# Plain float32 products instead of three-way splits, and a transposed outer product, in a hybrid attention layer on 8 cores

### What is the reference?

```python
h = rms_norm(x, g_norm) * (1.0 + scale) + shift      # shift, scale, gate = split(silu(c) @ ada_w + ada_b)
qa, ka, va, ga, qb, kb, vb, gb, za, zm = split_columns(h @ w_in)
ya = swa_sink_attention(qa, ka, va, sinks) * silu(ga)            # window of two chunks of 64
log_alpha = log_sigmoid(za @ w_alpha + b_alpha) / 16
# gated linear attention: per chunk c
#   S_c = diag(prod alpha) S_{c-1} + sum_s (k_s * prod_{j>s} alpha_j) v_s^T ;  o_t = q_t^T S_{chunk(t)}
ob = gla_chunk_causal(qb, kb, vb, log_alpha)
yb = rms_norm(ob, g_head) * silu(gb)
merged = sigmoid(zm_a) * (ya @ w_br_a) + sigmoid(zm_b) * (yb @ w_br_b)
out = rms_norm(x + gate * (merged @ w_out), final_norm_g)
```

### What does the change do?

The splits go, with the tiles and the semaphores that carry them: every product is one matmul on float32 operands as they were loaded or computed. The outer product is accumulated transposed: the rows of x are the stationary operand and the 256 decayed keys the moving one, in eight matmuls instead of four, so that the sum needs no transposes. The freed SBUF goes to a weight ring of 16 quarters (8 before), to six blocks of columns (4 before) and to four pairs of keys (2 before). The squares of the first blocks' columns are added on VectorE ahead of a single matmul with ones, for six blocks instead of four. The gate's share of `ada_t` comes in two loads of 2 MB during the scan instead of eight of 512 KB after it, and the order of the scan's work changes: `decay_sums`, `za_transpose` and `decay_logits` run one pair further ahead of `outer`, and the core's own first products follow one pair earlier. The merge's last sum moves from GpSimd to VectorE.

```diff
-XT_RING, XR_RING = 4, 8
+XT_RING, XR_RING, KZ_RING = 6, 8, 4
-RING = 8
+RING = 16
-            def three(o, a_hi, a_lo, b_hi, b_lo, start, stop):
-                mm(o, a_hi, b_hi, start=start, stop=False)
-                mm(o, a_hi, b_lo, start=False, stop=False)
-                return mm(o, a_lo, b_hi, start=False, stop=stop)
...
             def keys(s):
-                    last = three(key_bank(s)[:, :KZ], cols_high_of(s)[:, k, :], cols_low_of(s)[:, k, :],
-                                 wkz_hi[:, k, :], wkz_lo[:, k, :], k == 0, k == KB - 1)
+                    last = mm(key_bank(s)[:, :KZ], cols_of(s)[:, k * P:(k + 1) * P], wkz[:, k, :], start=k == 0, stop=k == KB - 1)
...
             def column_sums(s):
-                for k in range(KB):
-                    last = mm(c_acc[:, s:s + 1], xr_raw[:, 4 + s % 2, k * P:(k + 1) * P], ones[:, 0:1], start=k == 0, stop=k == KB - 1)
+                mm(c_acc[:, s:s + 1], col_squares[:, s % 2, 0:P], ones[:, 0:1], start=True, stop=True).then_inc(cols_summed, 1)
...
             def decay_sums(p):
-                for part in parts:
-                    mm(c_acc[:], later_r[:], part, start=p == 0 and part is hi, stop=False, skip_group_check=True)
-                    last = mm(c_acc[:, 256:512], all_r[:], part[:, 0], start=False, stop=part is lo, skip_group_check=True)
+                mm(c_acc[:], later, part, start=p == 0, stop=False, skip_group_check=True)
+                mm(c_acc[:, 256:512], sixteenth[:], part[:, 0], start=False, stop=True, skip_group_check=True).then_inc(c_full, 1)
...
             def outer(s):
-                for hp in range(2):
-                    a = slice(hp * P, (hp + 1) * P)
-                    for half in range(2):
-                        b = slice(half * 512, (half + 1) * 512)
-                        o = g_acc[2 * hp + half][:]
-                        last = mm(o, kd_of(p)[:, i, a], rows_of(s)[:, b], start=s == 0, stop=s == PREFIX - 1)
+                for k in range(KB):
+                    last = mm(g_part(k), rows_of(s)[:, k * P:(k + 1) * P], kd_of(p)[:, i, :], start=s == 0, stop=s == PREFIX - 1,
+                              skip_group_check=True)
...
             def transposed(name, panel, c0, b, n, first, last_fill, ks=ALL, parts_ready=None):
-                            lambda o, k, wh, wl, st, sp_: three(o[:, :n], wh[:, cols], wl[:, cols], b_hi[:, k, -n:], b_lo[:, k, -n:], st, sp_),
+                            lambda o, k, wk, st, sp_: mm(o[:, :n], wk[:, cols], b[:, k, -n:], start=st, stop=sp_), parts_ready)
             def by_token(name, panel, a, t0, first, last_fill, c0=0, n=512, parts_ready=None):
-                            lambda o, k, wh, wl, st, sp_: three(o[:, :n], a_hi[:, k, rows], a_lo[:, k, rows], wh[:, cols], wl[:, cols], st, sp_),
+                            lambda o, k, wk, st, sp_: mm(o[:, :n], a[:, k, rows], wk[:, cols], start=st, stop=sp_), parts_ready)
...
-            def g_transpose(t):
-                        last = nc.tensor.transpose(ps_t[t % 2][:, dd * 256 + hp * P:dd * 256 + (hp + 1) * P],
-                                                   g_rows[:, hp, k * P:(k + 1) * P], ident)
...
             def scan_step(p, first, second):
                 first()
-                za_transpose(p - 1)
+                if p <= OWN:
+                    decay_sums(p - 1)
+                    za_transpose(p)
                 outer(2 * p - 4)
-                decay_logits(p - 1)
+                if p <= OWN:
+                    decay_logits(p)
                 second()
                 outer(2 * p - 3)
-                if p <= OWN:
-                    decay_sums(p - 1)
...
-            def w_low(q):
-                V.tensor_tensor(w_lo[:, r], w_raw[:, r], w_hi[:, r].bitcast(F32), ALU.subtract).then_inc(w_ready, 1)
-            def cols_low(s):
-                V.tensor_tensor(cols_low_of(s).rearrange("p k n -> p (k n)"), cols_raw_of(s),
-                                cols_high_of(s).rearrange("p k n -> p (k n)").bitcast(F32), ALU.subtract).then_inc(xt_ready, 1)
-            def w_high(q):
-                A(w_hi[:, q % RING], w_raw[:, q % RING], ACT.Copy).then_inc(w_hi_ready, 1)
-            def cols_high(s):
-                A(cols_high_of(s).rearrange("p k n -> p (k n)"), cols_raw_of(s), ACT.Copy).then_inc(xt_hi_ready, 1)
```

More of the change, by code:

```diff
@@ L51 @@
 QUARTERS = 4 * PANELS
-RING = 8
-LOW_RANK_AT = (0, 32, 64)
+RING = 16
 SUMMED_FROM = 3
[L55 to L60, removed]
+SCALE_TILES = ((0, 1), (2, 3), (4, 5), (6,), (7,))
+SHIFT_TILES = ((0,), (1, 2), (3, 4), (5, 6), (7,))
+GATE_TILES = ((0, 1, 2, 3), (4, 5, 6, 7))
+TABLES = dict(mod_b=24, norm_g=8, head_g=1, c=KB, ident=P, valid=BLOCKS, later=P, upto=P, suffix=P, chunks=2, dist=2 * WIN)
+TABLES_FIRST = 24 + 8 + 1 + KB + P + BLOCKS
 PIECES = ((0, 0, 512), (1, 0, 512), (0, 512, 512), (1, 512, 256), (1, 768, 256))
-EARLY_SPLITS = range(4)
-LATE_SPLITS = range(4, RING)
 ORDER = [("kz", s) for s in range(BLOCKS)]
@@ L73 @@
 ORDER += [("out", n) for n in range(len(PIECES))]
-SQUARE_ORDER = [4, 5, *range(PREFIX, BLOCKS), *range(KEY_LEAD, PREFIX)]
-RMS_FIRST = 4
-RMS_ORDER = [2, OWN, *range(KEY_LEAD // 2, OWN)]
+BY_COLUMN = (4, 2)
+SUMMED_BY_COLUMN = sum(BY_COLUMN)
+RMS_ORDER = [3, OWN, 4, 5, 6]
+SQUARE_ORDER = [2 * p + i for p in RMS_ORDER for i in range(2)]
 BLOCK_ORDER = [*range(PREFIX - 1, -1, -1), *range(BLOCKS - 1, PREFIX - 1, -1)]
@@ L284, in build @@
     S = {n: sem(n) for n in names}
[L285 to L297, removed]
@@ L298, in build @@
     acc_free = [sem(f"acc_free{i}") for i in range(2)]
[L299 to L301 removed]
+    scale_loaded = [sem(f"scale_loaded{i}") for i in range(len(SCALE_TILES))]
+    shift_loaded = [sem(f"shift_loaded{i}") for i in range(len(SHIFT_TILES))]
+    gate_loaded = [sem(f"gate_loaded{i}") for i in range(len(GATE_TILES))]
@@ L449, in _ @@
             sp.dma_start(wkz_raw[:], wkz_in).then_inc(wkz_loaded, 16)
-            ada(ada_scale, 1, scale_loaded, 2)
             cols(0)
-            ada(ada_scale, 1, scale_loaded, 3)
-            ada(ada_scale, 1, scale_loaded, 4)
+            scale(2)
             cols(1)
-            ada(ada_shift, 0, shift_loaded, 0)
+            scale(3)
+            scale(4)
             cols(2)
+            shift_part(0)
+            cols(3)
+            shift_part(1)
+            cols(4)
+            shift_part(2)
@@ L457, in _ @@
+            cols(5)
+            shift_part(3)
+            shift_part(4)
             sp.dma_start(sink8, sinks.partition_broadcast(P)).then_inc(consts_loaded, 16)
-            for at, n in zip(LOW_RANK_AT, (RANK + 1, RANK, RANK + 1)):
-                sp.dma_start(w_al_raw[at:at + n, :], w_alpha[0:n, :]).then_inc(consts_loaded, 16)
+            sp.dma_start(w_al[:], w_alpha).then_inc(consts_loaded, 16)
             sp.dma_start(tables[:, TABLES_FIRST:], tables_in[:, TABLES_FIRST:]).then_inc(consts_loaded, 16)
-            ada(ada_shift, 0, shift_loaded, 1)
@@ L462, in _ @@
-            cols(3)
-            ada(ada_shift, 0, shift_loaded, 2)
-            ada(ada_shift, 0, shift_loaded, 3)
-            ada(ada_shift, 0, shift_loaded, 4)
-            cols(4)
-            cols(5)
+            cols(6)
+            rows(6)
+            rows(7)
+            cols(7)
+            rows(0)
+            rows(1)
+            cols(8)
+            for s in (*range(PREFIX, BLOCKS), 2, 3):
+                rows(s)
+            cols(9)
             rows(4)
             rows(5)
-            cols(6)
@@ L471, in _ @@
-            rows(0)
-            cols(7)
-            rows(1)
-            for s in (*range(PREFIX, BLOCKS), 2, 3, 6, 7):
-                rows(s)
-            cols(8)
-            cols(9)
-            sp.wait_ge(xr_squared, 2 + TB)
-            sp.dma_start(h_raw[:], x_own).then_inc(xo_loaded, 16)
+            sp.wait_ge(xr_squared, SQUARE_ORDER.index(BLOCKS - 1) + 1)
+            sp.dma_start(h[:], x_own).then_inc(xo_loaded, 16)
             rows(8)
+            cols(10)
             rows(9)
-            for p in range(3, OWN):
-                for s in (2 * p + 4, 2 * p + 5):
-                    if s < BLOCKS:
-                        cols(s)
+            cols(11)
@@ L486, in _ @@
+            gate(0)
+            gate(1)
+            for p in range(5, PAIRS):
+                for s in (2 * p, 2 * p + 1):
                     if s < PREFIX:
                         rows(s)
-                for q in range(*{3: (0, 0), 4: (0, 0), 5: (0, 3), 6: (3, 6)}[p]):
+                    if s + 2 < BLOCKS:
+                        cols(s + 2)
+                for q in range(*{5: (0, 2), 6: (2, 8), 7: (8, 8)}[p]):
                     quarter(q)
-            for q in range(6, RING):
+            for q in range(8, RING):
@@ L558, in bank_free, with keys_first @@
                     pe.wait_ge(acc_free[f % 2], freed(ORDER[f - 2]))
+            def keys_first():
+                for k in range(KB):
+                    pe.wait_ge(wkz_ready, k + 1)
+                    for s in range(2):
```

(265 more changed lines are left out.)

593 lines of the change are left out of this document (171 added, 422 removed).

### Where does the old version spend its time?

One profiled execution on the slowest core, in us unless ns is written; L12 is line 12 of the kernel. 1 busy time (PEld: TensorE's weight loads), 2 busy tenths in 40 slices (PEclk: granted clock), 3 DMA queues, 4 the chain that ended last, 5 costly groups with the idle time before them and its releaser, 6 DMA issues.

```text
span 365.7 us, 5224 instructions; the slowest of 8 cores (355.5 to 365.7 us)
## 1 busy us (share of the span) xinstructions
PE 313.8 (86%) x2022; PEld 265.2 (73%) x2022; DVE 220.6 (60%) x463; ACT 170.5 (47%) x315; POOL 27.6 (8%) x29
## 2 busy tenths in 40 slices
PE   4039995989986979999699989899996979999992
PEld 3039995945753757667699878788995969999791
DVE  1687784563465678456157577628775661755845
ACT  2336318674374652546342846525624244643512
POOL 0000000000000000000000111100000000268121
PEclk9998999999998999999969999999998799999998
DMA  7999749985451480000424280067056869654303
GB/s 188 304 346 343 257 94 289 339 299 186 146 172 60 135 323 3 0 3 0 178 111 153 79 344 2 0 232 228 3 143 262 234 232 335 235 227 125 110 0 115
DMA packets 17276, 62.48 MB, mean 171 GB/s; under 512 B 1970, under 2 KB 2148, under 8 KB 16996
## 3 DMA queue, kind: packets, MB, share of 16 engines
q1 hardware_dynamic: 16692, 60.58, 48.8%
q10 hardware_dynamic: 560, 1.57, 1.4%
HBM read 61.10 MB, written 1.05 MB: 170 GB/s over the span
## 4 chain that ended last, share of the span: by engine, by line
PE 50%; DVE 17%; DMA 13%; ACT 12%; issue 3%; POOL 2%; SPq 1%; DVEq 0%; ACTq 0%; POOLq 0%
PE bank L550 11%; PE bank L551 11%; PE bank L552 11%; PE bank L658 10%; DMA w_raw<-in_w_panels 6%; DMA ada_scale<-in_ada_t 5%; DVE w_lo L1155 5%; ACT tmp L1494 2%; ACT w_hi L1517 2%; DMA xr_raw<-in_x_rows 2%; PE bank L587 1%; DVE xt_lo L1020 1%; DVE ada_scale L976 1%; DMA gate_b_tile<-in_ada_t 1%; POOL m_lo L529 1%
## 5 line engine op out<-in xcount | busy, mean ns | idle before, releaser
L1155 DVE TENSOR_TENSOR w_lo<-w_raw,w_hi 128x1024 fp32r<-128x1024 f32 x52 | 62.3, 1221 | 38.9 <-ACT w_hi L1517 38.5
L550 PE MATMUL bank<-h_hi,w_hi 128*128 128x256 f32 (+1 forms) x192 | 58.8, 306 | 6.1 <-DVE w_lo L1155 4.4
L1517 ACT ACTIVATE w_hi<-w_raw 128x1024 fp32r<-128x1024 f32 x52 | 53.3, 1052 | 21.8 <-DMA w_raw<-in_w_panels 21.7
L551 PE MATMUL bank<-h_lo,w_hi 128*128 128x256 f32 (+1 forms) x192 | 56.7, 296 | 0.0
L552 PE MATMUL bank<-h_hi,w_lo 128*128 128x256 f32 (+1 forms) x192 | 56.6, 295 | 0.0
L550 PE MATMUL bank<-wkz_hi,xt_hi 128*128 128x272 f32 x96 | 31.2, 325 | 18.4 <-DVE xt_lo L1020 18.3
L550 PEld LDWEIGHTS bank<-h_hi,w_hi 128*128 128x128 f32 x192 | 38.7, 202 | 7.7 <-DVE w_lo L1155 5.2
L551 PEld LDWEIGHTS bank<-h_lo,w_hi 128*128 128x128 f32 x192 | 38.8, 202 | 0.3 <-issue 0.2
L552 PEld LDWEIGHTS bank<-h_hi,w_lo 128*128 128x128 f32 x192 | 38.6, 201 | 0.0
L550 PEld LDWEIGHTS bank<-wkz_hi,xt_hi 128*128 128x128 f32 x96 | 20.2, 210 | 20.1 <-DVE xt_lo L1020 16.1
L658 PE MATMUL bank<-xr_raw,kd 128*128 128x512 f32 x64 | 28.7, 593 | 2.1 <-DVE kd L1126 2.1
(11 more groups left out here) (250 smaller groups left out, 678.1 us busy)
## 6 DMA issues: line engine op xcount, KB each, us to landing
w_raw<-in_w_panels SPq DMA_DIRECT2D x52, 512.0 KB, 6.1
xt_raw<-in_x_cols SPq DMA_DIRECT2D x12, 512.0 KB, 12.2
xr_raw<-in_x_rows SPq DMA_DIRECT2D x12, 512.0 KB, 6.1
ada_shift<-in_ada_t SPq DMA_DIRECT2D x3, 1024.0 KB, 13.4
ada_scale<-in_ada_t SPq DMA_DIRECT2D x2, 1024.0 KB, 13.8
xt_raw_more<-in_x_cols SPq DMA_DIRECT2D x4, 512.0 KB, 7.0
gate_a_tile<-in_ada_t SPq DMA_DIRECT2D x4, 512.0 KB, 5.3
gate_b_tile<-in_ada_t SPq DMA_DIRECT2D x4, 512.0 KB, 6.3
```

Source lines behind the costliest of these rows:

```text
L550: mm(o, a_hi, b_hi, start=start, stop=False)
L551: mm(o, a_hi, b_lo, start=False, stop=False)
L1155: V.tensor_tensor(w_lo[:, r], w_raw[:, r], w_hi[:, r].bitcast(F32), ALU.subtract).then_inc(w_ready, 1)
L1517: A(w_hi[:, q % RING], w_raw[:, q % RING], ACT.Copy).then_inc(w_hi_ready, 1)
```

### How fast was the old version?

| | before |
|---|---|
| time, median of 3 runs | 369.37 us (369.26 to 394.94) |
| time of the profiled execution | 367.54 us, its span 365.7 us |
| TensorE matmuls, busy | 313.8 us, 86% of the span, 2022 records |
| TensorE weight loads, busy | 265.2 us, 73% |
| VectorE, busy | 220.6 us, 60% |
| ScalarE, busy | 170.5 us, 47% |
| GpSimd, busy | 27.6 us, 8% |
| chain that ended last | TensorE 50%, VectorE 17%, DMA 13%, ScalarE 12% |
| moved from HBM | 61.10 MB read, 170 GB/s over the span |

### What was predicted before the run?

The prediction took TensorE as the limit, busy for 313.8 of 365.7 us. It added about 55 us of TensorE work and took off 24 us of waits: 369 + 55 - 24 = 400 us, between 384 and 418.

### What happened to the run time?

The kernel now needs 5.7% more time.

The changed kernel takes 389.62 us (median of 4 runs, 388.65 to 391.02); the kernel before, run beside it, takes 369.31 us. The ratio is 1.057 with a 95% interval of 1.0511 to 1.0629: slower by 20.3 us. The ratio leaves out one slow execution of the kernel before, of 394.94 us. The profiled execution took 390.23 us, its span is 388.4 us.

What follows compares the result with a forecast made beforehand.

Steps and rivals of the forecast that it cites:

- fourth pass: TensorE's products: four passes of plain float32 replace three matmuls, about 0.45 us against 0.36 for 256 columns.
- 24 us of TensorE's idle time: TensorE's waits on splits, to be won back: 18.3 us before the keys, 3.6 before the first wide products, some elsewhere.
- a wait on the split columns: TensorE before the keys' products: a wait of 18.3 us, counted as won back.
- the price of a step: Plain product of 256 columns on TensorE: about 0.45 us, from the outer product's 64 records in 28.7 us.
- the own products: The core's own products on TensorE: 436 steps, +0.09 us each, +39 us.
- the keys: The keys' products on TensorE: 128 steps of 272 columns, +0.1 us each, +13 us.
- decay sums and logits: Decay sums and logits on TensorE, also going to plain float32: an estimate of +12 us.
- The column sums: Column sums on TensorE: their 64 records, 7.4 us, nearly vanish.
- the transposes: Transposes of the state on TensorE: about 2 us saved.
- The way to 372 us: Whole kernel: only the own products' growth remains beside the waits won, about 372 us; within 2% was given 8%.
- the front: Kernel's front, TensorE idle some 33 us: in the 372 us case it absorbs the keys' and decay's extra passes.
- the wider weight ring: Weight loads: in the 372 us case the wider ring closes the later gaps; no separate size given.

### Why was the prediction right, and where its terms were off?

**The direction and the main mechanism were right.** The prediction said that a step of 256 columns goes from three passes to four on an engine that is already the limit. The main cause of the measured 20.3 us is this fourth pass. In the changed kernel, with these products made of three float32r matmuls on a stand-in tile that all of them read in place of the real operands, the time was 349.63 us, and with one plain float32 product on the same tile 389.64 us: 40.0 us for the pass, everything else being equal.

The Trainium skill, "FP8 and Floating Point Precision", section TensorE Precision Notes, says that true float32 takes four passes through the array, high and low parts of both operands crossed. The trace of the changed kernel agrees: at the full granted clock, 2.4 GHz, a plain product of 256 columns takes 0.431 us, which is 4.04 clock cycles for a column; one float32r matmul, with a start every 0.12 us, takes 1.13 cycles for a column.

**The rest of the change is a gain, about 18 us.** Without splits, with the new order, the wider ring and the transposed sum, but with three matmuls in each of those products, the kernel took 349.63 us where the kernel before took 367.19 beside it. So the balance is +40.0 - 17.6 = +22.4 us in those runs, and +20.3 us in the runs of the change itself. How the gain divides between the splits, the order and the rings was not tried apart.

**The gain came from the waits, but mostly not from those that the prediction priced; that the sums agree is luck.** It counted 24 us of TensorE's idle time to be won, 18.3 of them a wait on the split columns before the keys' products. The idle time fell from 51.9 us (365.7 - 313.8) to 28.6 us (388.4 - 359.8), by 23.3 us. But in the first 62 us, where 15.4 of those 18.3 us lie, it fell only from 23.6 to 21.1 us: there loads stand behind the splits, and after the change the keys' products wait 12.8 us for the columns of x. With the plain product alone put into the kernel before, every split still made and waited for, the idle time there is 21.3 us, as after the change; with three matmuls to a product it is 23.4 us without the splits and 23.6 with them. So taking the splits away won next to no idle time there. From 62 to 354 us it fell by 20.7 us, from 21.1 to 0.4, and for these the prediction had under 9 us (24 - 15.4). Of the waits listed there before, 12.0 us are on splits and 9.6 on the decayed keys, the gates and the attention. That 173 us less work on VectorE and ScalarE bought no more is because nearly all of it had run beside a busy TensorE.

**What was mis-sized is the price of a step.** The prediction took 0.45 us for a plain product of 256 columns, from the outer product's busy time divided by its records, and so +0.09 us a step and +39 us for the own products, and +0.1 us a step and +13 us for the keys: 52 us. A busy time of groups holds the tail of the last matmul of each group. Run back to back, a product takes 0.431 us (0.459 for the keys), +0.071 and +0.081 us a step, 31 + 10 = 41 us, where the pair of runs on the stand-in tile shows 40.0 us of time and 42.9 us of TensorE's busy time. That is about the distance from the forecast 400 us to the measured 389.6. The same trace had the better number: five records of 512 columns in 2.31 us, of which the last is 0.593 us long, are 0.43 us each from start to start.

**Smaller terms.** For decay sums and logits +12 us was forecast; their busy time grew by 7.5 us (20.8 to 28.3). The column sums fell from 7.4 to 1.7 us, by 5.7 where all 7.4 were counted. In all TensorE gained 46.0 us where 55 were forecast. The pair, the decays, the column sums and the transposes (2.6 us) make 42.9 + 7.5 - 5.7 - 2.6 = 42.1 us; the other 4 us are not accounted for.

**The way to 372 us did not open.** The prediction's rival at 372 us supposed that the front, where loads and chains between engines leave TensorE idle, would take up the extra passes of the keys and the decays, and that the wider weight ring would close the later gaps, so that only the own products' growth remained beside the waits won. By the terms that it names it comes to 369 + 39 - 24 = 384 us; what takes off the other 12 is not said. The later gaps did close, from 21.1 to 0.4 us of idle time; whether by the wider ring was not tried apart. But from 101 to 354 us TensorE is then busy for 252.94 of 253 us, so every pass added there shows in the time, also most of those of the keys and the decays, since by 62 us only seven of the 16 blocks have their keys. Where there are waits a pass does hide: with the plain product put into the kernel before, splits and all, it cost 27.0 us instead of 40.0; 9.9 us of listed waits vanished under it, and TensorE's busy time grew by 36.1 us.

**The transposed outer product** costs TensorE per block what the old form did (3.46 against 3.44 us). Put alone into the kernel before, it made it slower by 0.8% (0.4 to 1.2%), not faster by the transposes that it saves; why is open.

### What carries over to other kernels?

Price a replaced instruction by the distance between starts in a back-to-back run, not by busy time over count, and check the sum against the engine's idle time: the work freed on VectorE and ScalarE here, 173 us, went with 23.3 us less idle time on TensorE. Ask also what lies behind a wait: the operand that came last may itself have been held by a load, and then taking it away wins little. Three float32r matmuls on split operands beat one plain float32 product by 16% per step of 256 columns (0.36 against 0.431 us), so with TensorE as the limit splitting pays as long as it runs beside the matmuls: in the kernel before, with its splits, the plain product cost 27.0 us. The two halves of a change like this one interact: cheaper surroundings were worth about 18 us under three matmuls, but only some 4 to 5 us under the plain product (ratios to the kernel before of 1.0699 with the old surroundings and 1.057 with the new).

### What did the runs show of the hardware that was not expected?

A pass inside a plain float32 matmul is cheaper than a float32r matmul of its own: 0.431 / 4 = 0.108 us for 256 columns against 0.12 us from start to start. So the fourth pass costs 20% a step, not a third. One plain matmul leaves two records with a weight load each, three float32r matmuls leave three; the difference was not taken further apart.

A wait can cost more than its length. In the kernel before, TensorE stood idle for 3.59 us ahead of 183.09 us, for the split of a weight. Behind it the matmuls of 320 columns start 0.27 us apart up to 188.3 us, and 0.15 us apart from 188.7 us on, as ahead of the wait; the granted clock is 0.50, its level of 1.2 GHz, from 183 to 186 us. From 183.52 to 188.32 us, 18 starts take 4.80 us; at 0.15 us they would take 2.7, so the clock cost some 2 us beside the 3.59 of the wait, an estimate from these distances (start us, length us, engine, line, operation, tiles, count, idle time before; then a stretch: window, its length, PE, PEld, DVE, ACT and POOL busy, granted clock, DMA share, GB/s):

```profile
183.09 0.64 PE L550 MATMUL bank<-h_hi,w_hi 128*128 128x320 f32 x1 [3.59 <-DVE w_lo L1155]
183.52 0.47 PE L551 MATMUL bank<-h_lo,w_hi 128*128 128x320 f32 x1
183.79 0.47 PE L552 MATMUL bank<-h_hi,w_lo 128*128 128x320 f32 x1
...
188.70 0.32 PE L550 MATMUL bank<-h_hi,w_hi 128*128 128x320 f32 x1
188.85 0.31 PE L551 MATMUL bank<-h_lo,w_hi 128*128 128x320 f32 x1
```

```profile
183.00:186.00 3.00, 2.91 (x11) 2.92 (x12) 0.94 (x3) 3.00 (x5) 0.00 (x0) 0.50 0.76 311
```

In the kernel after, the granted clock stayed at its full level of 1.00, 2.4 GHz, from 101 to 354 us, while TensorE was busy for at least 252.84 of these 253 us on each of the eight cores; the lower shares (0.76 from 0 to 22 us, where it was busy for 4.86 us, 0.87 from 22 to 60 us, 0.96 from 60 to 101 us) lie ahead of that, and one of 0.93 in the tail behind it.
